# TensorE multiplies a cleared buffer from the start, and tile 0 is stored in two transfers

**Profiler page.** The page is one execution under the profiler, slowest core; times in us unless marked ns, Lnnn a source line. Parts: engine busy times, 40 slices in busy tenths (PEclk is TensorE's granted clock), DMA queues, the critical chain, the costliest instruction groups (busy, mean ns, idle before and its releaser), DMA issues.

```text
span 998.3 us, 15643 instructions
## 1 busy us (share of the span) xinstructions
PE 981.3 (98%) x6346; PEld 841.4 (84%) x6346; DVE 679.9 (68%) x834; ACT 543.2 (54%) x708; POOL 42.9 (4%) x68
## 2 busy tenths in 40 slices
PE   7999999999999999999999999999999999999997
PEld 6787777898888888887889888888899898888885
DVE  5689887688777787777767555656656566555564
ACT  6676654476555565634445444444555455444452
POOL 1220000000000005000000000000000000000000
PEclk9999999999999999999999999999999999999999
DMA  8354335466656555844347565656554446656541
GB/s 299 107 192 148 120 121 177 162 211 211 208 170 210 170 168 163 262 146 155 118 136 259 186 209 187 207 184 201 184 167 135 155 141 214 208 172 206 173 164 43
DMA packets 121283, 175.89 MB, mean 176 GB/s; under 512 B 3167, under 2 KB 89770, under 8 KB 121226
## 3 DMA queue, kind: packets, MB, share of 16 engines
q1 hardware_dynamic: 118860, 168.82, 51.3%
q0 software_dynamic: 1600, 5.09, 1.6%
q10 hardware_dynamic: 766, 1.16, 0.4%
HBM read 173.82 MB, written 1.25 MB: 175 GB/s over the span
## 4 chain that ended last, share of the span: by engine, by line
PE 74%; issue 19%; DVE 3%; DMA 2%; ACT 1%; POOL 1%; SPq 0%; POOLq 0%; DVEq 0%; ACTq 0%
PE ps L1851 21%; PE ps L1901 16%; PE ps L1872 10%; PE ps L1900 7%; PE ps L1888 5%; PE ps L1915 3%; PE ps L1923 2%; DMA raw<-in_w_in 1%; PE ps L2141 1%; PE ps L2336 1%; PE ps L1903 1%; PE ps L1966 1%; DVE w_lo L1090 1%; PE ps L2169 1%; PE ps L2397 1%
## 5 line engine op out<-in xcount | busy, mean ns | idle before, releaser
L1090 DVE TENSOR_TENSOR w_lo<-raw,w_hi 128x2048 fp32r<-128x2048 f32 (+3 forms) x153 | 345.4, 2261 | 124.8 <-ACT w_hi L548 124.5
L1901 PE MATMUL ps<-x_both,w_hi 128*128 128x512 f32 x992 | 342.7, 396 | 0.0
L548 ACT ACTIVATE w_hi<-raw 128x2048 fp32r<-128x2048 f32 (+3 forms) x161 | 302.3, 1879 | 58.1 <-PE ps L1851 40.1
L1900 PE MATMUL ps<-x_both,w_lo 128*128 128x256 f32 x868 | 242.0, 279 | 0.0
L1901 PEld LDWEIGHTS ps<-x_both,w_hi 128*128 128x128 f32 x992 | 179.1, 188 | 34.5
L1900 PEld LDWEIGHTS ps<-x_both,w_lo 128*128 128x128 f32 x868 | 163.6, 189 | 5.5
L803 ACT ACTIVATE work<-ps 128x512 f32<-128x512 f32 x66 | 39.3, 596 | 150.2 <-PE ps L1901 134.3
L1851 PE MATMUL ps<-w_hi,x_both 128*128 128x512 f32 (+1 forms) x320 | 101.6, 388 | 0.2 <-DVE w_lo L1090 0.2
L1851 PE MATMUL ps<-w_hi,hid_hi 128*128 128x512 f32 x240 | 93.8, 391 | 0.0
L1851 PE MATMUL ps<-w_hi,hid_lo 128*128 128x512 f32 x240 | 93.4, 389 | 0.0
L1851 PE MATMUL ps<-w_lo,hid_hi 128*128 128x512 f32 x240 | 93.4, 389 | 0.0
(11 more groups left out here) (294 smaller groups left out, 1275.4 us busy)
## 6 DMA issues: line engine op xcount, KB each, us to landing
raw<-in_ffn_w SPq DMA_DIRECT2D x66, 1024.0 KB, 5.1
raw<-in_w_up SPq DMA_DIRECT2D x22, 1024.0 KB, 5.0
raw<-in_hgrn_w_in SPq DMA_DIRECT2D x16, 1024.0 KB, 5.4
raw<-in_w_in SPq DMA_DIRECT2D x12, 1024.0 KB, 5.4
raw<-in_moba_w_in SPq DMA_DIRECT2D x12, 1024.0 KB, 5.2
raw<-in_w_down SPq DMA_DIRECT2D x11, 1024.0 KB, 4.9
raw<-in_w_out SPq DMA_DIRECT2D x4, 1024.0 KB, 5.1
raw<-in_hgrn_w_out SPq DMA_DIRECT2D x4, 1024.0 KB, 5.4
```

The costliest lines, as they stand in the source:

```text
L548: act.activation(w_hi[:, n % RING, 0:kc * cols], raw[:, n % RING, 0:kc * cols], ACT.Copy).then_inc(s["hi_ready"], 1)
L1090: dve.tensor_tensor(w_lo[:, n % RING, sl], raw[:, n % RING, sl], f32(w_hi[:, n % RING, sl]), ALU.subtract).then_inc(s["lo_ready"], 1)
L1900: pe.matmul(out[:, 0, :], w_lo[:, n % RING, at], x_hi[:, k, :], start=False, stop=False)
L1901: ins = pe.matmul(out, w_hi[:, n % RING, at], x_both[:, k, :, :], start=(k == 0), stop=(k == DC - 1))
```

**Old kernel.**

| what | value |
|---|---|
| time, median of 3 runs (lowest to highest) | 999.62 us (999.4 to 999.64) |
| profiled execution: its own time, its span | 1000.1 us, 998.3 us |
| TensorE busy | 981.3 us, 98% of the span |
| VectorE, ScalarE, GpSimd busy | 679.9, 543.2, 42.9 us |
| chain that ended last | PE 74%, issue 19%, DVE 3%, DMA 2%, ACT 1%, POOL 1% |
| mean granted TensorE clock | 0.998 |
| last stores: size, issue to landing | 512 KB 2.6 us; 256 KB 2.6 and 2.8 us |

**Task.**

```python
def first_block(x, positions, ...):
    hn = rmsnorm(h, norm_mix_g[l])
    proj = jnp.einsum('bsd,de->bse', hn, w_in[l])      # first product
    ...
def second_block(x, ...):
    h = x
    for layer in range(DEPTH_2):
        ...
        h = h + swiglu(rms_norm(h, norm_ffn[layer]), ffn_w13[layer], ffn_w2[layer])
    return rms_norm(h, final_norm)                     # what is stored
```

**Patch.** VectorE clears 128x128 of `xn` as its first instruction. TensorE waits for that and multiplies the cleared square with itself nine times into PSUM bank 7, before it waits for the identity; then four multiplications of the identity with itself instead of two. On ScalarE `scale_half(0)` moves from between the squares of tile 1 to behind them. Tile 0 leaves as two transfers of 256 KB, the half that VectorE scales first.

```diff
+        blank = xn[:, 0, 0:P]
...
+            sp.wait_ge(s["out_b"], 1)
+            sp.dma_start(out[0, 0:P, 512:D], h[:, 0, 512:D]).then_inc(s["out_done"], 16)
             sp.wait_ge(s["out_a"], 1)
-            sp.wait_ge(s["out_b"], 1)
-            sp.dma_start(out[0, 0:P, :], h[:, 0, :]).then_inc(s["out_done"], 16)
+            sp.dma_start(out[0, 0:P, 0:512], h[:, 0, 0:512]).then_inc(s["out_done"], 16)
             sp.wait_ge(s["out_b"], 2)
             sp.dma_start(out[0, P:S, 512:D], h[:, 1, 512:D]).then_inc(s["out_done"], 16)
-            sp.wait_ge(s["out_done"], 48)
+            sp.wait_ge(s["out_done"], 64)
...
             for t in range(TT):
                 act.wait_ge(s["last_added"], 2 * t + 1)
                 act.activation(xn[:, t, 0:512], h[:, t, 0:512], ACT.Square, accum_out=ssq_half[:, t:t + 1]).then_inc(s["half_ready"], 1)
-                if t == 1:
-                    scale_half(0)
                 act.wait_ge(s["last_added"], 2 * t + 2)
                 act.activation(xn[:, t, 512:D], h[:, t, 512:D], ACT.Square, accum_out=ssq[:, 16 + t:17 + t]).then_inc(s["ssq_ready"], 1)
+            scale_half(0)
             scale_half(1)
...
+            dve.memset(blank, 0.0).then_inc(s["blank"], 1)
             dve.memset(minus_half, -0.5).then_inc(s["setup"], 1)
...
-            def keep_busy(bank, count):
+            def keep_busy(bank, count, operand):
                 for _ in range(count):
-                    pe.matmul(ps[:, bank, 0:P], ident, ident, start=True, stop=True)
+                    pe.matmul(ps[:, bank, 0:P], operand, operand, start=True, stop=True)
...
+            pe.wait_ge(s["blank"], 1)
+            keep_busy(7, 9, blank)
             pe.wait_ge(s["const_in"], 16)
-            keep_busy(7, 2)
+            keep_busy(7, 4, ident)
             turn_x(0)
             ...
             turn_x(1)
-            keep_busy(7, 2)
+            keep_busy(7, 2, ident)
```

More of the change, by code:

```diff
@@ L303, in build @@
         names = """small_in mix_in first_in first_hi first_lo gate_scale first_x taps_in pos_in posrow_in const_in shapes_in gain_in table_in masks_in final_in final2_in bias_out bias_in out_done
-            setup warmed vrow_T vcol_done taps_T taps_done bias_ps bias_sb trig_ready
+            setup blank warmed vrow_T vcol_done taps_T taps_done bias_ps bias_sb trig_ready
             hi_ready lo_ready products_done
```

**Estimate beforehand.** TensorE was taken as the limit nearly all the time, except at the two ends that the change touches. With 0 for the start, 999.62 - 0.43 (end) + 0.1 (stores) gave 999.3 us, range 998.7 to 1000.1 us.

**After the run.** New time over old: 0.9987, so close to no change.

| what | before | after |
|---|---|---|
| time, median (lowest to highest) | 999.62 us (999.1 to 1001.2), 22 runs | 998.38 us (997.45 to 999.43), 22 runs |
| profiled execution: its own time, its span | 1000.1, 998.3 us | 998.7, 996.9 us |
| last product's last add starts, and from there to the end of the span | 991.56, 6.74 us | 990.59, 6.31 us |

The ratio is 0.9987, with a 95% interval of 0.9981 to 0.9993: 1.24 us faster, between 0.7 and 1.9 us.

A forecast was written before the change was run, and what follows sets the result against it.

The forecast's parts named there:

- The end, 0.43 us: After the last add: with tile 0's scaling behind the squares, last square through tile 1's stores all come 0.43 us sooner.
- The 0.1 us given back to stores in each other's way: At the end: tile 0's second transfer, nearly a microsecond later, can run into tile 1's stores; costs 0.1 us.
- The start, "I count 0": Before the first product: early full speed gains 0 us, since TensorE waits for weights and low parts until 14.00 us.
- the first sentence: Whole kernel: TensorE is the limit nearly always, but the change touches only the two ends, where it isn't.
- The rival, a slower kernel by late transposes: Start: cleared operand doesn't raise speed, first product about 1 us behind, about 1000.3 us; slower by over 0.2%: chance 0.03.

**Why the prediction was wrong.**

The kernel became 1.24 us faster (0.7 to 1.9 us), where 0.3 us was forecast. Two parts of it are found, of about the same size: the end, 0.43 us, which was forecast, and 0.4 us that was not. The main cause of what was missed, as far as it is found, is a pause of TensorE in the middle of the kernel, near 471 us, which the forecast did not look at: in the trace before it is 1.51 us long, after the change 1.06 us. The change's additional instructions move the place in TensorE's program at which the next 16 KB of instructions are needed, and the transfer that brings them starts earlier against the work around it: 0.11 us behind the start of 64 short multiplications before, 0.56 us ahead of it after. In all seven traces with this pause TensorE goes on 2.3 to 2.6 us after that transfer's start; that it waits for just this transfer is read from these times, as no run delayed the transfer by itself. With 44 multiplications of 8x8 at the start, which compute nothing and leave the identity's first four multiplications as slow as before (1.22 us), and no other change, the transfer started 3.0 us ahead, the pause was gone and the kernel took 997.88 us for 999.54 us.

- **The end, 0.43 us.** The forecast let the last square, the variance, the power, the scaling and tile 1's stores come 0.43 us sooner, as ScalarE no longer scales tile 0 ahead of that square. Right: from the last add to the end it is 6.31 us after the change and 6.26 us with the end alone changed, and 6.70 to 6.77 us in the six traces with the old end.
- **The 0.1 us given back to stores in each other's way.** It did not appear: 6.31 is 0.43 below 6.74. The second half of tile 0 was to leave nearly a microsecond later than the whole did; it leaves 2.08 us behind the last add instead of 1.42 us, 0.66 us later.
- **The start, "I count 0".** For the first product it held: TensorE started it at 10.12 us for 10.19 us, as ScalarE's split waits for the weights until 9.04 us (9.12 us before). With the start alone changed, TensorE was at full speed by 4.65 us and still began the product at 10.03 us. The variance step of the first block came at 24.66 and 24.56 us in those two, and at 24.74 us before: the early work is worth 0.2 us or so at most. In the six traces without the nine squares it came between 24.69 and 24.95 us, so that much is close to what varies anyway.
- **The step that failed** is the first sentence, that the change touches only the two ends. The nine blank squares and two more of the identity are 22 multiplications and 22 weight loads, 44 places in the program. The pause moved from behind the 60th to behind the 38th of 64 short multiplications, exactly 22. It did so too with 22 additional multiplications of 8x8 that gave no early speed (1.05 us long), and with 44 instructions of waits near 385 us and the start of before (0.26 us long). In the change it was 0.45 us shorter, and the work behind it 0.39 us further ahead.
- **The rival, a slower kernel by late transposes.** The speed did rise later than hoped: the identity's eight instructions took 1.92 us. The transposes made up for it (1.30 us for 1.92 us), and the first product wasn't late. Where two wide multiplications took the place of the identity's and all transposes were slow, the product did start 0.49 us later than before, and the kernel still took 999.51 us for 999.57 us.

The sum by the traces is 0.43 at the end, 0.39 for the pause and 0.08 at the start: 0.90 us of 1.24 us. Another 0.15 us was lost again near 446 us in the one trace of the change, where the same shift of places makes a second, short pause (with the start alone changed it was 0.53 us long); that leaves 0.75 us. Both lie inside the interval. The remaining 0.3 to 0.5 us isn't explained. The timed runs of the change spread over 2 us, and the traced execution, with 998.7 us, is above their median. The difference of the two traces, 1.4 us, would seem to explain all, but 0.60 us of it is a wait of TensorE for constants at 27.2 us. It is not the change's work: three traces whose start put the instruction transfer at the same place, or left the start alone altogether, had no such wait, and the trace with the change's start alone had one of 0.25 us.

The Trainium skill bears on this in Advanced Engine Details and Errata, section ISA Cache: an engine's instructions come in lines of 16 KB, which are 256 instructions. The traces agree on the size, 16 KB for each transfer on instruction queue q8. By that rule 44 more places are a sixth of a line, and 256 more would put the pause back where it was, an estimate from that page that no run here tried.

The table holds the traces against the times. A pause is TensorE's time without work within the short multiplications of 445 to 477 us.

| kernel | variance step at | pauses | last add to end | median against its own before |
|---|---|---|---|---|
| before | 24.74 us | 1.51 us | 6.74 us | |
| the change | 24.66 | 1.06 | 6.31 | -1.24 us |
| the end alone changed | 24.79 | 1.56 | 6.26 | -0.67 |
| the start alone changed | 24.56 | 0.53 + 1.40 | 6.70 | -0.81 |
| 22 multiplications of 8x8 added at the start | 24.95 | 1.05 | 6.76 | -0.34 |
| two wide multiplications for the identity's | 24.94 | 1.29 | 6.73 | -0.06 |
| 44 multiplications of 8x8 added at the start | 24.80 | 0 | 6.72 | -1.66 |
| 88 met waits added near 385 us | 24.69 | 0.26 (weight loads) | 6.77 | +4.87 |

Of these times only those of the change, of the 44 multiplications of 8x8 and of the waits lie clear of none by their intervals. The waits' time is that of the standstill and the low clock that they bring near 385 us.

The row that doesn't add up is the start alone: its traced execution, at 1000.27 us, was its slowest, so its pauses need not be those of its median.

**What to carry to other kernels.**

In long straight code an edit anywhere in an engine's program can move all its later instruction transfers, as it did here on TensorE, which is busy 98% of the time; look for "issue" idle time in stretches of very short instructions, and compare how many instructions stand on each side of it before and after. Look also at how long before the end of the gap a transfer on the instruction queue started: here it was 2.3 to 2.6 us each time. In this kernel such a pause was worth 1.5 us, more than the edit that moved it. For a gain of a tenth of a per cent one trace of each kernel is too little: what only one of several traces with the same program shows, as the 0.60 us wait for the constants here, isn't to be put down to the change.

**What the runs showed of the hardware.**

Waits that are long since met are not free on TensorE: 88 of them, compiled into 44 instructions (the later pause moved by 22 multiplications and their 22 weight loads), stretched a standstill of 0.84 us to 4.20 us. The granted clock then fell to its lower level, 1.2 GHz, in the middle of the kernel. The view is that of stretches: us, busy us of TensorE's multiplications (number), weight loads, VectorE, ScalarE, GpSimd, granted clock, DMA share, GB/s.

```profile
380.00:385.00 5.00, 4.74 (x37) 4.07 (x35) 3.26 (x10) 2.07 (x7) 2.73 (x4) 1.00 0.68 210
389.00:391.00 2.00, 1.82 (x8) 1.85 (x9) 2.00 (x2) 0.00 (x0) 1.63 (x2) 0.50 0.00 0
391.00:393.00 2.00, 2.00 (x12) 2.00 (x11) 1.22 (x1) 0.00 (x0) 0.00 (x0) 0.50 0.82 221
396.00:400.00 4.00, 4.00 (x36) 4.00 (x35) 2.58 (x2) 3.97 (x5) 0.00 (x0) 1.00 0.89 296
```

TensorE had done nothing from 384.98 to 389.18 us; in 391 to 393 us it ran 12 multiplications, 6 a microsecond at 0.50, and 9 a microsecond at 1.00 in 396 to 400 us. The standstill is 3.4 us longer than before, and the low clock cost more on top.

At the start the row of the granted clock doesn't fit the lengths of the instructions. It shows 1.00 for 3 to 6 us of the kernel after, where the blank squares and the identity take 0.23 to 0.24 us an instruction, while the identity's four at 9.08 us take 0.61 us together:

```profile
3.00:6.00 3.00, 3.00 (x16) 3.00 (x16) 0.00 (x0) 0.00 (x0) 0.00 (x0) 1.00 1.00 344
```

The trace's own records of the clock begin only at 7.30 us in this kernel, at 8.66 us in the kernel before and at 4.19 us with the start alone changed, each with the full clock. For the time ahead of them there is no record, and the lengths of the instructions are what shows the speed.

The same work doesn't raise the speed at the same moment: the blank squares and then the identity were slow until 6.8 us in the trace of the change, and the identity was fast from 4.65 us in the trace with the start alone changed. The Trainium skill says so too, in TensorE: Matmul & The Clock Gate, section What's actually happening: how many cold multiplications, those at the slow clock, a kernel shows differs from run to run. The traces agree.
